# One event list for five engine programs: convolution chunks placed beside the loading of x, the q/k/v blocks and the attention steps

### What is the reference?

```python
xn = _rms_norm(h, norm_w)
p = jnp.einsum('ntd,de->nte', xn, w_in)
q, k, v, z_a, b, c, hc, z_b, g_a, g_b = jnp.split(p, _split_points(), axis=-1)
q = _rope(_rms_norm(q.reshape(n, t, N_HEADS, HEAD_DIM), q_norm_w), pos)
k = _rope(_rms_norm(k.reshape(n, t, N_KV_HEADS, HEAD_DIM), k_norm_w), pos)
v = v.reshape(n, t, N_KV_HEADS, HEAD_DIM)
o_a = attend(q, k, v, sinks)                    # window of 128 keys, with sinks
u = jnp.where(valid[None, :, None], c * hc, 0)
u_ext = jnp.concatenate([conv_prefix.astype(u.dtype), u], axis=1)
o_b = b * _causal_conv(u_ext, conv_w)           # depthwise, width 3
br_a = jnp.einsum('nte,ed->ntd', o_a * jax.nn.silu(z_a), w_proj_a)
br_b = jnp.einsum('nte,ed->ntd', o_b * jax.nn.silu(z_b), w_proj_b)
mixed = jax.nn.sigmoid(g_a) * br_a + jax.nn.sigmoid(g_b) * br_b
return h + jnp.einsum('ntd,de->nte', mixed, w_out), k, v, u_ext
```

### Which lines change?

A function `make_plan` writes one list of events, and the programs of TensorE, ScalarE, VectorE and GpSimd all walk through it in the same order. An event is one of the four products of a convolution chunk (`B`), an x block (`X`), a q/k/v block (`Q`), a part of an attention step (`S0`, `F`, `S1`, `PV`, `T`), or a load (`W` for convolution weights, `L` for others). Two channel groups of the convolution stand among the x blocks, four among the q/k/v blocks, two among the attention steps. A q/k/v block starts when all of `xnT` is there. PSUM is divided anew: each convolution product has one bank instead of two, the q/k/v products rotate over three banks instead of four, and the two score tiles of an attention step share one pair of banks. `cbuf`, `ybuf` and the gate buffer are single. `xbuf` has four buffers instead of three. In the first two stages the root of the norms and the silu of zb are computed with Ln and Exp (and a product on VectorE), and beside attention the silu with Tanh. GpSimd makes a rotary table for each block instead of two whole tables at the start. The merge and the output projection are as they were.

```diff
+QLAG = 4
+PRE_J, Q_J = 2, 6
+ITEMS = ([(j, t) for t in range(5) for j in range(PRE_J)] + [(j, t) for j in range(PRE_J, 8) for t in range(5)])
+ITEM = {jt: k for k, jt in enumerate(ITEMS)}
+K_PRE, K_Q = PRE_J * 5, Q_J * 5
+KINDS = ("c", "h", "zb", "b")
+Q_FULL_TILES = 13
...
+def make_plan():
+    plan = []
+    due = []
+    def add(*ev):
+        plan.append(ev)
+        for d in list(due):
+            d[0] -= 1
+            if d[0] <= 0:
+                due.remove(d)
+                plan.append(d[1])
+    def conv(k, e):
+        add("B", k, e)
+        if k < NB and ITEMS[k][1] == 4:
+            ch = 4 * ITEMS[k][0] + e + RING
+            due.append([2, ("W", ch)])
+    for ch in range(RING):
+        plan.append(("W", ch))
+    add("X", 0)
+    add("X", 1)
+    x = 2
+    for k in range(K_PRE):
+        for e in range(4):
+            conv(k, e)
+            if e % 2 and x < NX:
+                add("X", x)
+                x += 1
+                if x in (8, 10):
+                    add("L", "wq%d" % (x // 2 - 4))
+    add("L", "masks")
+    t, load, full = 0, 0.0, 0
+    weight = [1.7 if q[0] == "kv" else 2.75 for q in QITEMS] + [1.0] * QLAG
+    total = sum(weight)
+    for k in range(K_PRE, K_Q):
+        for e in range(4):
+            conv(k, e)
+            full += 0.25 if ITEMS[k][1] else 0.05
+            while t < NQ + QLAG and load < total * full / Q_FULL_TILES:
+                add("Q", t)
+                load += weight[t]
+                if t == NX:
+                    add("L", "wq2")
+                elif t == NX + 18:
+                    add("L", "wza1")
+                elif t == NQ:
+                    add("L", "wza0")
+                elif t == NQ + QLAG - 1:
+                    add("L", "cache")
+                t += 1
+    k, e = K_Q, 0
+    for i in range(-LEAD, NS + 2):
+        add("S0", i)
+        add("F", i)
+        add("S1", i)
+        add("PV", i - 1)
+        n = 0
+        while k < NB and n < 2:
+            conv(k, e)
+            n += 1 if ITEMS[k][1] == 0 else 2
+            k, e = (k, e + 1) if e < 3 else (k + 1, 0)
+        if k == NB and e < 4 and n == 0:
+            conv(NB, e)
+            e += 1
+        add("T", i - 1)
+    add("L", "wo")
+    for d in due:
+        plan.append(d[1])
+    plan += [("W", ch) for ch in range(32 + RING, 64)]
+    return plan
...
+        def conv_bank(k, e):
+            return (6, 7, 0, 1)[e] if k < K_Q else (6, 7, 6, 7)[e]
+        XT_BANK, Q_BANK, QT_BANK = (4, 5), (2, 3, 5), 4
+        SC, PVO, ZA_BANK, OT_BANK = pair[0], pair[1], 4, 5
...
+        cbuf = sb("cbuf", R1, [128, 520])
+        ybuf = sb("ybuf", R1 + 2080, [128, 512])
+        gbuf = sb("gbuf", R1 + 4128, [128, 512])
+        ubuf = [sb("ubuf%d" % i, R1 + 6176 + 2080 * i, [128, 514]) for i in range(3)]
...
     def tensor_program(e):
+                elif ev[0] == "B" and ev[1] < NB:
+                    _, k, ty = ev
+                    j, t = ITEMS[k]
+                    c0, w, wh = TILES[t]
+                    ch = 4 * j + ty
+                    if t == 0:
+                        e.wait_ge(d_ring[ch % RING], 16 * (ch // RING + 1))
+                    if ty == 0:
+                        if k < K_PRE:
+                            e.wait_ge(s_xev, 2 + 4 * t)
+                        if k > 0:
+                            e.wait_ge(s_cev, k)
+                            if k >= K_Q:
+                                e.wait_ge(s_g, k)
+                    elif ty == 1:
+                        if k > 0:
+                            e.wait_ge(s_u, k)
+                            if k >= K_Q:
+                                e.wait_ge(s_y3, k)
+                    elif ty == 2:
+                        if k >= K_Q:
+                            e.wait_ge(s_cev, k + 1)
+                        elif k > 0:
+                            e.wait_ge(s_g, k)
+                    else:
+                        if k >= K_Q:
+                            e.wait_ge(s_u, k + 1)
+                        elif k > 0:
+                            e.wait_ge(s_y3, k)
+                    width = wh if ty < 2 else w
+                    o = bank(conv_bank(k, ty))[:, 0:width]
+                    for kk in range(8):
+                        ins = e.matmul(o, lhsT=ring[ch % RING][:, kk, :], rhs=xnT[:, kk, c0:c0 + width],
+                                       start=(kk == 0), stop=(kk == 7))
+                    ins.then_inc(s_b[ty], 1)
...
+                elif ev[0] == "Q":
+                    t = ev[1]
...
+                        if t == 0:
+                            e.wait_ge(s_xev, NX)
+                        if t >= 3:
+                            e.wait_ge(s_qn, t - 2)
+                            e.wait_ge(s_v, min(t - 2, NX))
+                        for k in range(8):
+                            ins = e.matmul(bank(Q_BANK[t % 3]), lhsT=xnT[:, k, ucol(u)], rhs=wqkv[w % 2][:, k, :],
+                                           start=(k == 0), stop=(k == 7))
+                        ins.then_inc(s_qmm, 1)
                     n = t - 4
...
+                    if i == 0 and kb == 0:
+                        e.wait_ge(d_ck, 32)
+                        e.wait_ge(s_g, K_Q)
...
+                    else:
+                        e.wait_ge(s_exp, 2 * i + kb)
...
     def scalar_program(e):
-                e.activation(out=rsx[i % 2][:], in_=ssx[i % 2][:], func=AF.Sqrt, bias=EPS, scale=1.0 / D).then_inc(s_xrt, 1)
+                e.activation(out=rsx[i % 2][:], in_=ssx[i % 2][:], func=AF.Ln, bias=EPS, scale=1.0 / D).then_inc(s_xln, 1)
+                e.wait_ge(s_xln, i + 1)
+                e.activation(out=rsx[i % 2][:], in_=rsx[i % 2][:], func=AF.Exp, scale=-0.5).then_inc(s_xrt, 1)
+            e.preload_act_table_set("natural_log_exp_and_others")
...
-                e.activation(out=szb[m % 2][:, 0:w], in_=bank(6 + m % 2)[:, 0:w], func=AF.Silu).then_inc(s_sz, 1)
+                    if k < K_Q:
+                        e.activation(out=gbuf[:, 0:w], in_=z, func=AF.Exp, scale=-1.0).then_inc(s_e1, 1)
+                        e.wait_ge(s_e1, k + 1)
+                        e.activation(out=gbuf[:, 0:w], in_=gbuf[:, 0:w], func=AF.Ln, bias=1.0).then_inc(s_e2, 1)
+                        e.wait_ge(s_e2, k + 1)
+                        e.activation(out=gbuf[:, 0:w], in_=gbuf[:, 0:w], func=AF.Exp, scale=-1.0).then_inc(s_sz, 1)
+                    else:
+                        e.activation(out=gbuf[:, 0:w], in_=z, func=AF.Tanh, scale=0.5).then_inc(s_sz, 1)
...
+                        e.activation(out=rq[n % 2][:, 0:nh], in_=ssq[n % 2][:, 0:nh], func=AF.Ln, bias=EPS,
+                                     scale=1.0 / 64).then_inc(s_qln, 1)
+                        e.wait_ge(s_qln, n + 1)
+                        e.activation(out=rq[n % 2][:, 0:nh], in_=rq[n % 2][:, 0:nh], func=AF.Exp,
+                                     scale=-0.5).then_inc(s_rq, 1)
...
+                elif ev == ("S0", -LEAD):
+                    e.preload_act_table_set("exp_and_others")
...
+            e.preload_act_table_set("sigmoid_and_others")
...
     def vector_program(e):
-                e.reciprocal(out=rsx[i % 2][:], in_=rsx[i % 2][:]).then_inc(s_xri, 1)
-                e.wait_ge(s_xri, i + 1)
...
+                elif ev[0] == "B" and ev[2] == 3 and ev[1] < NB:
+                    k = ev[1]
+                    j, t = ITEMS[k]
+                    w = TILES[t][1]
+                    cw = convw if k < K_Q else convh
+                    tap, yv = taps_of(k)
+                    e.wait_ge(s_y0, k + 1)
+                    e.wait_ge(s_u, k + 1)
+                    if t == 0:
+                        e.wait_ge(s_usin, j + 1)
+                    elif t >= 2:
+                        e.wait_ge(s_car, n_carry(k))
+                    e.scalar_tensor_tensor(out=yv, in0=tap[1], scalar=cw[:, j, 1:2], in1=yv, op0=ALU.mult,
+                                           op1=ALU.add).then_inc(s_y1, 1)
+                    e.wait_ge(s_y1, k + 1)
+                    e.scalar_tensor_tensor(out=yv, in0=tap[0], scalar=cw[:, j, 0:1], in1=yv, op0=ALU.mult,
+                                           op1=ALU.add).then_inc(s_y2, 1)
+                    z = bank(conv_bank(k, 2))[:, 0:w]
+                    e.wait_ge(s_sz, k + 1)
+                    if k < K_Q:
+                        e.tensor_tensor(out=gbuf[:, 0:w], in0=gbuf[:, 0:w], in1=z, op=ALU.mult).then_inc(s_g, 1)
                     else:
+                        e.scalar_tensor_tensor(out=gbuf[:, 0:w], in0=gbuf[:, 0:w], scalar=1.0, in1=z, op0=ALU.add,
+                                               op1=ALU.mult).then_inc(s_g, 1)
...
         def gpsimd_program(e):
+                        wi = 1 if kind == "kv" else 0
+                        e.tensor_tensor(out=tab[n % 4][:], in0=rot[:, u, :, :],
+                                        in1=wqk[:, wi, :].unsqueeze(1).broadcast_to([128, 2, 64]),
```

(157 more changed lines are left out.)

661 lines of the change are left out of this document (325 added, 336 removed).

### What did one profiled run look like?

The page is one execution under the profiler, slowest core; times in us unless marked ns, Lnnn a source line. Parts: engine busy times, 40 slices in busy tenths (PEclk is TensorE's granted clock), DMA queues, the critical chain, the costliest instruction groups (busy, mean ns, idle before and its releaser), DMA issues.

```text
span 945.2 us, 15647 instructions; the slowest of 8 cores (935.3 to 945.2 us)
## 1 busy us (share of the span) xinstructions
PE 780.3 (83%) x5045; PEld 404.4 (43%) x5112; DVE 497.9 (53%) x900; ACT 302.7 (32%) x567; POOL 136.4 (14%) x146
## 2 busy tenths in 40 slices
PE   1366755565699999999978888868999999999998
PEld 1133322222344444444445555544444444444443
DVE  1367777777455555555537888873332223322333
ACT  3467533323222222222326656551111111112000
POOL 1522354544300000000000000000000000000000
PEclk9789999999799999999999999987999999999999
DMA  7456242900539122311230000042220223200694
GB/s 187 112 150 174 42 68 45 45 7 1 84 45 184 35 45 45 46 18 28 46 52 2 2 1 2 2 80 77 45 39 11 42 45 45 43 4 1 224 312 154
DMA packets 32655, 61.17 MB, mean 65 GB/s; under 512 B 12160, under 2 KB 13056, under 8 KB 32000
## 3 DMA queue, kind: packets, MB, share of 16 engines
q0 software_dynamic: 20304, 26.39, 20.3%
q1 hardware_dynamic: 12272, 33.79, 11.3%
HBM read 76.97 MB, written 13.51 MB: 96 GB/s over the span
## 4 chain that ended last, share of the span: by engine, by line
PE 61%; DVE 11%; issue 9%; POOL 8%; ACT 4%; DMA 4%; DVEq 1%; SPq 1%; ACTq 0%; POOLq 0%
PE p_pair L433 25%; PE p_pair L338 25%; POOL s_tS L819 7%; PE p_pair L446 6%; ACT s_PT L545 3%; DVE s_qn L607 3%; DVE s_onb L742 2%; DMA s_xbuf<-xin 2%; DMA s_stT<-state_t 2%; PE p_pair L412 1%; PE p_pair L403 1%; PE p_pair L365 1%; DVE s_xnb L572 1%; DVE s_rq L603 1%; PE p_pair L314 1%
## 5 line engine op out<-in xcount | busy, mean ns | idle before, releaser
L338 PE MATMUL p_pair<-s_xnT,s_ring 128*128 128x512 bf16 (+2 forms) x1256 | 236.2, 349 | 2.1 <-ACT s_qT L476 0.8
L338 PEld LDWEIGHTS p_pair<-s_xnT,s_ring 128*128 128x128 bf16 x1280 | 116.3, 99 | 121.8 <-issue 1.3
L433 PE MATMUL p_pair<-s_xnT,s_ring 128*128 128x512 bf16 (+1 forms) x616 | 130.0, 350 | 2.6 <-DVE s_qT L708 1.1
L314 PE MATMUL p_pair<-s_wqkv,s_xnT 128*128 128x512 bf16 x402 | 104.2, 401 | 6.8 <-DMA s_wqkv<-w_qkv 5.6
L433 PEld LDWEIGHTS p_pair<-s_xnT,s_ring 128*128 128x128 bf16 x640 | 58.9, 100 | 62.4 <-issue 3.0
L403 PE MATMUL p_pair<-s_xnT,s_wza 128*128 128x256 bf16 (+1 forms) x576 | 66.5, 271 | 20.3 <-DVE s_za L723 15.1
L300 PE MATMUL p_pair<-s_ident,s_qb 128*128 128x128 bf16 x172 | 18.8, 225 | 63.4 <-DVE s_qb L595 62.3
L757 DVE TENSOR_TENSOR s_m<-s_sgb,p_pair 128x512 f32<-128x512 f32 (+1 forms) x40 | 24.3, 608 | 87.9 <-PE p_pair L433 87.3
L545 ACT ACTIVATE s_PT<-p_pair 128x1024 bf16<-128x1024 f32 x66 | 64.1, 1021 | 17.4 <-PE p_pair L365 17.4
L819 POOL TENSOR_TENSOR s_tS<-s_qn,s_tabq 128x512 f32<-128x512 f32 x34 | 59.8, 1757 | 64.8 <-DVE s_qn L607 64.8
L433 PE MATMUL p_pair<-s_obT,s_ring 128*128 128x512 bf16 (+1 forms) x320 | 65.8, 349 | 0.0
(11 more groups left out here) (90 smaller groups left out, 878.0 us busy)
## 6 DMA issues: line engine op xcount, KB each, us to landing
s_xbuf<-xin SPq DMA_DIRECT2D x18, 512.0 KB, 6.5
s_xo<-xin SPq DMA_DIRECT2D x17, 512.0 KB, 6.5
y<-s_xo SPq DMA_DIRECT2D x34, 256.0 KB, 4.2
s_ring<-w_b POOLq DMA_DIRECT2D x32, 256.0 KB, 4.6
s_ring<-w_g POOLq DMA_DIRECT2D x32, 256.0 KB, 4.7
s_wqkv<-w_qkv POOLq DMA_DIRECT2D x6, 512.0 KB, 11.0
s_wza<-w_za POOLq DMA_DIRECT2D x8, 256.0 KB, 9.0
s_wo<-w_o POOLq DMA_DIRECT2D x2, 1024.0 KB, 11.5
```

Source lines behind the costliest of these rows:

```text
L314: ins = e.matmul(bank(n % 4), lhsT=xnT[:, k, ucol(u)], rhs=wqkv[w][:, k, :], start=(k == 0), stop=(k == 7))
L338: ins = e.matmul(o, lhsT=ring[ch % RING][:, k, :], rhs=xnT[:, k, c0:c0 + width], start=(k == 0), stop=(k == 7))
L433: ins = e.matmul(o, lhsT=ring[ch % RING][:, k, :], rhs=src[:, k, c0:c0 + w], start=(k == 0), stop=(k == 7))
```

### What were the times without the change?

| | before |
|---|---|
| time, median of 3 runs (range) | 949.83 us (949.12 to 949.86) |
| the profiled execution's own time / its span on the slowest core | 946.44 / 945.2 us |
| spans of the eight cores | 935.3 to 945.2 us |
| busy TensorE matmul / weight load | 780.3 (83%) / 404.4 us |
| busy VectorE / ScalarE / GpSimd | 497.9 (53%) / 302.7 (32%) / 136.4 us (14%) |
| chain of work that ended last: TensorE / VectorE / issue / GpSimd | 61% / 11% / 9% / 8% |

### Did it help?

Run time went up by 2.0%.

The changed kernel takes 969.0 us (median of 4 runs, 968.13 to 969.38) against 949.85 us (949.12 to 950.03) of the kernel before on the same chip. The ratio is 1.0202 with a 95% interval of 1.0184 to 1.0219: it is 2% slower.

What follows compares the result with a forecast made beforehand. Each of the first three stages was bounded by engine work plus gaps: 105, 235 and 207 us, together 547 instead of 644, so a span near 848 and 853 us. It predicted 855 us, 8 times in 10 between 830 and 895.

Steps and rivals of the forecast that it cites:

- x and two channel groups: First stage, x arriving beside two eighths of the convolution: some 80 us of ScalarE after a start of 20, estimated 105 us.
- q/k/v and four channel groups: Second stage, all 52 blocks and half the convolution: some 215 us of VectorE, about 220 of TensorE, estimated 235 us.
- attention and two channel groups: Attention stage: 164 us before, with 59 us of matmul and 38 of VectorE more, estimated 207 us.
- merge and output projection: The stretch from the merge on: claimed to stay the same, 301 us.
- idle TensorE: First three stages outside the convolution: about 158 us of unused TensorE time, to be filled with the convolution's matmuls.
- The way to the other side: In-order engines with single buffers could wait at every event: q/k/v 300, attention 260, x 125, about 990 us.
- a chance of 6%: Whole kernel: the chance given to the change being slower, 0.06, against 0.93 for faster by over 0.2%.

### Why was the prediction wrong?

The forecast was 855 us, within 830 to 895; the kernel took 969.0 us and is 2% slower than the 949.85 us before. The forecast gave each of the first three stages the busy time of its fullest engine, plus an allowance:

| stage | forecast | measured | off by |
|---|---|---|---|
| x and two channel groups | 105 | 130.1 | +25.1 |
| q/k/v and four channel groups | 235 | 257.6 | +22.6 |
| attention and two channel groups | 207 | 277.5 | +70.5 |
| merge and output projection | 301 | 301.5 | +0.5 |

**Attention: the step that failed, and the main cause of the measured outcome.** The forecast said "with 59 us of matmul and 38 of VectorE more I estimate 207 us". The busy times were about right: it summed to 184 us of TensorE and 163 of VectorE, and 198 (at a granted clock of 0.91) and 157 us were measured. But the forecast let the fuller engine set the pace, with 23 us allowed for gaps, and did not look at the new order within a step. The event list puts the z_a product ahead of the second score product and the value product, and its eviction behind all else that VectorE does in a step. So TensorE and VectorE take turns: z_a product, score, value product, then denominator, convolution, mask, gate, z_a eviction, then the next z_a product, 7.7 us a step where the kernel before took 4.18. TensorE waited 61.5 us for z_a evictions (15.1 before) and VectorE 79.3 us for value products. With only the events reordered, so that the z_a product stands behind the value product and the convolution product between the score products, attention took 204.6 us instead of 277.5 (193.2 instead of 262.5, counted from the first score product) and the kernel 902.3 us: 5% faster than before instead of 2% slower, and close to the 207 us forecast for that stage. With the order kept and all convolution taken out of attention the stage still took 295 us, or some 229 us by estimate if TensorE's lower clock in that run (0.66) is taken off; the kernel before took 158.1 us for attention without convolution. Thus the order of the events, not the added work, turned the gain into a loss. Which of the two moved events counts for how much was not separated.

**The q/k/v stage: one product was mis-sized.** The forecast took 124 us of VectorE for the 52 blocks from durations before, with the cosine product at 0.69 us. It now takes 1.72 us on the 34 q blocks, 35 us more, since it starts 0.26 us after GpSimd's sine product and ends only 0.55 us behind it; before, it started 0.03 us ahead of it. With VectorE's order changed so that the cosine product starts with the sine product and the sum of squares, which reads one SBUF tensor, follows it, the cosine product took 0.72 us and the stage 246.8 us. This accounts for 10.8 of the 22.6 us. Part of what VectorE saved went into waits that this order opened (12.8 us ahead of the cosine product, 9.1 us ahead of the rotary sum). Where the rest lies was not settled: in that run, from 200 to 342 us, TensorE is busy 125 of 142 us and VectorE 119, so neither is full.

**The first stage: the start and the stretch behind it were mis-sized.** The forecast allowed 20 us before the convolution, which leaves 85 of its 105 us from there on; 31.6 and 98.5 us were measured, 11.6 and 13.5 us more. The first convolution product started at 31.6 us, because the third x block was there only at 28.8 us, and ScalarE, in program order, squares it before it copies the second block, which that product reads. With the q/k/v weight loads held back the third block came no sooner and the stage ended only 4.0 us earlier. Behind the start ScalarE, whose work the forecast took for the pace, is busy for only 64.9 of the 98.5 us and TensorE for 78.9: from 51.7 to 112.9 us the chain goes from TensorE to ScalarE and back, at some 21 us for four x blocks. What makes the first x blocks late stays open.

**What was right.** The work left the convolution's own stage and filled idle TensorE: up to the z_a product the kernel needs 387.7 us, where the kernel before needed 427.2 with the same share of the convolution. The merge kept its time. The way to the other side that the forecast named, engines in one common order waiting for one another at every event, is what happened in attention (it priced that at 260 us, and 277.5 were measured) and, in size, beside x (125 and 130.1 us), but not in the q/k/v stage (300 and 257.6 us). The mistake was to give a slower kernel a chance of 6% without following one attention step through the list, with the trace's durations, from one z_a product to the next.

### What carries over to other kernels?

When several in-order engines follow one list of events, follow one round of it by hand: for each wait on a bank or a buffer, add up what stands between the release and the thing that needs it, on both engines. If a buffer's filler stands ahead of the work that the emptying engine waits for, and the emptying stands at the end of that engine's turn, the two engines take turns, and the sum of both counts instead of the larger. The sign is a stage in which no engine is full while two engines wait for each other (here the fullest, TensorE, was busy 71% of it). Moving two events in the list was worth 66.7 us of the kernel's time here, more than the 39.5 us that the change had gained in the stages ahead of attention.

### What did the runs show of the hardware?

**VectorE is held by GpSimd when it comes second.** In the timeline of the changed kernel the cosine product (line 874) starts behind the sine product (line 1017):

```profile
254.22 1.47 POOL L1017 TENSOR_TENSOR s_tS<-s_qn,s_tab 128x512 f32<-128x512 f32 x1 [1.74 <-DVE s_qn L843]
...
254.48 1.76 DVE L874 TENSOR_TENSOR s_tC<-s_qn,s_tab 128x512 f32<-128x512 f32 x1
```

In the run with rotary sum, norm, cosine and sum of squares in that order, the cosine product (line 866) starts first:

```profile
252.85 0.69 DVE L866 TENSOR_TENSOR s_tC<-s_qn,s_tab 128x512 f32<-128x512 f32 x1 [0.24 <-DVE s_qn L856]
...
252.88 1.80 POOL L1017 TENSOR_TENSOR s_tS<-s_qn,s_tab 128x512 f32<-128x512 f32 x1 [1.42 <-DVE s_qn L856]
...
253.46 0.68 DVE L875 TENSOR_REDUCE s_ssq<-s_sq 128x8 f32<-128x512 f32 x1
...
254.06 1.17 DVE L811 SCALAR_TENSOR_TENSOR s_ybuf<-s_ubuf,s_convw,s_ybuf 128x512 f32<-128x512 f32 x1
```

Whoever starts second grows: VectorE from 0.69 to 1.76 us, where the sine product still needed 1.21 us, and GpSimd from 1.47 to 1.80 us, where the cosine product still needed 0.66. The sum of squares, with one SBUF input, keeps its 0.68 us beside the sine product; the convolution's tap with two SBUF inputs (line 811), 0.75 us beside attention where GpSimd has no product, takes 1.17 us here. The Trainium skill, page "SBUF — State Buffer", section "Who interferes with whom", states this rule: a VectorE instruction with two SBUF inputs contends with a GpSimd instruction that reads SBUF, and "Issue order, not op shape, decides who blocks." The trace agrees, with the 0.69 and 1.76 us above.

**TensorE's clock fell in a stage of short waits.** In the run with all convolution moved out of attention TensorE was busy 187.6 of 295 us, 31 of its waits for the z_a eviction were at most 1.3 us long and the 34 ahead of the turn at most 2.0 us; still the mean granted clock of the stage was 0.66, so it spent much of the stage at the lower of its two levels (1.2 GHz), and 16 matmuls took 3.57 us instead of 1.91. In the kernel before, the same stage was granted 0.94:

```profile
485.70:643.80 158.10, 121.43 (x1549) 85.77 (x1550) 121.19 (x240) 86.82 (x107) 1.06 (x2) 0.94 0.09 18
```

The Trainium skill, page "TensorE: Matmul & The Clock Gate", section "Part 1: The HAM clock gate (the "warmup" mystery)", says that the throttled state is the default and that activity releases it; the run agrees with that, with TensorE idle for 107 of the 295 us and 0.66 granted. It makes a ring of waits dearer than the waits alone: some 66 us here, 187.6 instead of 121.4 us for as many matmuls.
